# Gate and up of a SwiGLU with k as the outer loop, weights read in rows of 4 KB

### What is the reference?

```python
def swiglu(h, w_gate, w_up, w_down):
    return (jax.nn.silu(h @ w_gate) * (h @ w_up)) @ w_down

    h = x
    for l in range(DEPTH):
        h = h + hybrid_mixer(rms_norm(h, norm_mix_w[l]), w_in[l], ...)
        h = h + swiglu(rms_norm(h, norm_ffn_w[l]), w_gate[l], w_up[l], w_down[l])
    return rms_norm(h, norm_final_w)
```

### Which lines change?

The rows of w_gate and w_up are now read whole, in spans of 1024, 1024 and 768 columns: a post is one DMA of one matrix (rows of 4 KB, 3 KB in the last span), and there are 48 posts for gate and up in place of 44. TensorE goes through the 8 blocks of k in the outer loop and through all columns in the inner one. It holds gate in the lower and up in the upper 64 partitions of six banks (0 to 5), so that all six are complete only when the last k is through. Then silu, product, turn and copy go bank by bank, with the products with w_down of a bank behind each copy. w_down accumulates in bank 7 in place of 4, the sums in bank 6 in place of 5.

```diff
-    def pair_block(col, width, first, n):
-
-        rows = slice(first, first + n)
-        return tuple((wt[0].rearrange("(k p) n -> p k n", p=P)[:, rows, col:col + width], (at * width, (at + 1) * width))
-                     for at, wt in enumerate((w_gate, w_up)))
+    def row_block(wt, n, col=0, width=D):
+
+        return ((wt[0].rearrange("(k p) n -> p k n", p=P)[:, n, col:col + width], (0, width)),)
 
-    GROUPS = [(col, min(2 * WIDE, F - col)) for col in range(0, F, 2 * WIDE)]
+    SPANS = [(col, min(D, F - col)) for col in range(0, F, D)]
+    NGU = -(-F // T)
+    GROUPS = [min(T, F - u * T) for u in range(NGU)]
...
-    for col, width in GROUPS:
-        deep = 2 * WIDE // width
-        posts += [pair_block(col, width, k, deep) for k in HALF_ORDER[::deep]]
-        gu_done.append(len(posts))
-    NGU = len(GROUPS)
+    posts += [row_block(wt, k, col, width) for k in HALF_ORDER for col, width in SPANS for wt in (w_gate, w_up)]
...
-            sg = sb("sg", [P, 2, WIDE])
-            fn = sb("fn", [P, 2, WIDE])
+            sg = sb("sg", [P, 2, T])
+            fn = sb("fn", [P, 2, T])
...
-                act.wait_ge(block_done, NBLOCK + gu_done[u])
+                act.wait_ge(block_done, NBLOCK + DOWN_AT - 2 * len(SPANS) + 2 * (u * T // D + 1))
...
-                act.activation(sg[:, u % 2, 0:n], ps[:, 6 + u % 2, 0:n], ACT.Silu, scale=rstd[:, TT:TT + 1])\
+                act.activation(sg[UP, u % 2, 0:n], ps[LO, u, 0:n], ACT.Silu, scale=rstd[LO, TT:TT + 1])\
                     .then_inc(gate_act, 1)
...
-                copy(fT[:, first:first + n, :].rearrange("p (s i) n -> p i s n", s=2),
-                     ps[:, u % 2, 0:n * OWN].rearrange("p (i s n) -> p i s n", s=2, n=OWN))\
-                    .then_inc(fT_ready, 1)
+                copy(fT[:, u * T // P:u * T // P + n, :], bank8(u)[:, 0:n, :]).then_inc(fT_ready, 1)
...
-                dve.scalar_tensor_tensor(out=fn[:, u % 2, 0:n], in0=ps[:, 6 + u % 2, n:2 * n],
-                                         scalar=rstd[:, TT:TT + 1], in1=sg[:, u % 2, 0:n], op0=ALU.mult,
+                dve.scalar_tensor_tensor(out=fn[UP, u % 2, 0:n], in0=ps[UP, u, 0:n],
+                                         scalar=rstd[UP, TT:TT + 1], in1=sg[UP, u % 2, 0:n], op0=ALU.mult,
                                          op1=ALU.mult).then_inc(f_ready, 1)
...
-            for u in range(NGU):
-                past(pe, f_ready, u - 1)
-                width = GROUPS[u][1]
-                for at, k in enumerate(HALF_ORDER):
-                    i = (gu_done[u - 1] if u else GU_AT) + at * width // (2 * WIDE)
...
-                    for s, rows in enumerate((LO, UP)):
-                        last = pe.matmul(ps[rows, 6 + u % 2, 0:width].rearrange("p (two n) -> p two n", two=2),
-                                         hT[:, k, :], pair[:, at * width % (2 * WIDE) // width, :,
-                                                           s * width // 2:(s + 1) * width // 2],
-                                         start=at == 0, stop=at == KT - 1)
...
-            turn_f(NGU - 1)
-            for n in range(FT):
-                pe.wait_ge(fT_ready, n // HALF + 1)
-                both_halves(4, DOWN_AT + n, fT[:, n, :], n == 0, n == FT - 1)
+            for at, k in enumerate(HALF_ORDER):
+                pe.wait_ge(hT_ready, at // HALF + 1)
+                for span, (col, width) in enumerate(SPANS):
+                    i = GU_AT + 2 * (at * len(SPANS) + span)
+                    pair_loaded(pe, i)
+                    for lo in range(0, width, T):
+                        n = min(T, width - lo)
+                        for s, rows in enumerate((LO, UP)):
+                            last = pe.matmul(ps[rows, (col + lo) // T, 0:n], hT[:, k, :],
+                                             post_slot(i + s)[:, lo:lo + n], start=at == 0, stop=at == KT - 1)
+                            if lo + n == width:
+                                last.then_inc(block_done, 1)
+                if at == HALF:
+                    sum_halves(0)
+            for u in range(NGU + 1):
+                if u < NGU:
+                    turn_f(u)
+                if u > 0:
+                    pe.wait_ge(fT_ready, u)
+                    for n in range((u - 1) * T // P, min(u * T // P, FT)):
+                        both_halves(7, DOWN_AT + n, fT[:, n, :], n == 0, n == FT - 1)
             sum_halves(1)
```

More of the change, by code:

```diff
@@ L96, in hybrid_block @@
     NBLOCK = len(blocks)
-    def row_block(wt, n, col=0):
-        return ((wt[0].rearrange("(k p) n -> p k n", p=P)[:, n, col:col + D], (0, D)),)
-    def pair_block(col, width, first, n):
-        rows = slice(first, first + n)
-        return tuple((wt[0].rearrange("(k p) n -> p k n", p=P)[:, rows, col:col + width], (at * width, (at + 1) * width))
-                     for at, wt in enumerate((w_gate, w_up)))
+    def row_block(wt, n, col=0, width=D):
+        return ((wt[0].rearrange("(k p) n -> p k n", p=P)[:, n, col:col + width], (0, width)),)
     OUT_ORDER = [s * HALF + j for j in range(HALF) for s in range(2)]
-    GROUPS = [(col, min(2 * WIDE, F - col)) for col in range(0, F, 2 * WIDE)]
+    SPANS = [(col, min(D, F - col)) for col in range(0, F, D)]
+    NGU = -(-F // T)
+    GROUPS = [min(T, F - u * T) for u in range(NGU)]
     HALF_ORDER = [s * HALF + 2 * j + n for j in range(2) for s in range(2) for n in range(2)]
@@ L118, in hybrid_block @@
     GU_AT = len(posts)
-    gu_done = []
-    for col, width in GROUPS:
-        deep = 2 * WIDE // width
-        posts += [pair_block(col, width, k, deep) for k in HALF_ORDER[::deep]]
-        gu_done.append(len(posts))
-    NGU = len(GROUPS)
+    posts += [row_block(wt, k, col, width) for k in HALF_ORDER for col, width in SPANS for wt in (w_gate, w_up)]
     DOWN_AT = len(posts)
@@ L555, in turned_pair @@
         def turned_pair(s):
-            return ps[:, 1 + 2 * s, 0:WIDE].rearrange("p (j s n) -> p j s n", j=2, s=2)
+            return ps[:, (1, 6)[s], 0:WIDE].rearrange("p (j s n) -> p j s n", j=2, s=2)
         def slot_free(eng, i):
@@ L693, in load_post @@
                     dst = post_slot(i)
-                    if len(src.shape) == 3:
-                        dst = dst.rearrange("p (k n) -> p k n", k=src.shape[1])[:, :, lo:hi]
-                    sp_.dma_start(dst, src).then_inc(post_load(i), 16)
+                    sp_.dma_start(dst[:, lo:hi], src).then_inc(post_load(i), 16)
             load(0)
@@ L1076, in _ @@
                     .then_inc(squared, 1)
-            for u in range(NGU):
-                act.wait_ge(block_done, NBLOCK + gu_done[u])
-                n = GROUPS[u][1] // 2
+            for u, n in enumerate(GROUPS):
+                act.wait_ge(block_done, NBLOCK + DOWN_AT - 2 * len(SPANS) + 2 * (u * T // D + 1))
                 if u == 0:
@@ L1455, in _ @@
             dve.wait_ge(summed, 1)
-            dve.tensor_scalar(ms[:, TT:TT + 1], ps[:, 5, 0:1], 1.0 / D, EPS, ALU.mult, ALU.add).then_inc(ms_ready, 1)
+            dve.tensor_scalar(ms[:, TT:TT + 1], ps[:, 6, 0:1], 1.0 / D, EPS, ALU.mult, ALU.add).then_inc(ms_ready, 1)
             def f_copy(u):
                 dve.wait_ge(f_turned, u + 1)
-                first, n = (x // P for x in GROUPS[u])
-                copy(fT[:, first:first + n, :].rearrange("p (s i) n -> p i s n", s=2),
-                     ps[:, u % 2, 0:n * OWN].rearrange("p (i s n) -> p i s n", s=2, n=OWN))\
-                    .then_inc(fT_ready, 1)
-            for u in range(NGU):
+                n = GROUPS[u] // P
+                copy(fT[:, u * T // P:u * T // P + n, :], bank8(u)[:, 0:n, :]).then_inc(fT_ready, 1)
+            for u, n in enumerate(GROUPS):
                 dve.wait_ge(gate_act, u + 1)
                 past(dve, f_turned, u - 1)
-                n = GROUPS[u][1] // 2
-                dve.scalar_tensor_tensor(out=fn[:, u % 2, 0:n], in0=ps[:, 6 + u % 2, n:2 * n],
-                                         scalar=rstd[:, TT:TT + 1], in1=sg[:, u % 2, 0:n], op0=ALU.mult,
+                dve.scalar_tensor_tensor(out=fn[UP, u % 2, 0:n], in0=ps[UP, u, 0:n],
+                                         scalar=rstd[UP, TT:TT + 1], in1=sg[UP, u % 2, 0:n], op0=ALU.mult,
                                          op1=ALU.mult).then_inc(f_ready, 1)
@@ L1476, in _ @@
             for s, cols in enumerate(HALVES):
-                dve.tensor_tensor(x3[:, cols], ps[:, 4, cols], x2[:, cols], ALU.add).then_inc(x3_ready, 1)
+                dve.tensor_tensor(x3[:, cols], ps[:, 7, cols], x2[:, cols], ALU.add).then_inc(x3_ready, 1)
             dve.wait_ge(x3_ready, 2)
@@ L1480, in _ @@
             dve.wait_ge(summed, 2)
-            dve.tensor_scalar(ms[:, TT + 1:TT + 2], ps[:, 5, 1:2], 1.0 / D, EPS, ALU.mult, ALU.add)\
+            dve.tensor_scalar(ms[:, TT + 1:TT + 2], ps[:, 6, 1:2], 1.0 / D, EPS, ALU.mult, ALU.add)\
                 .then_inc(ms_ready, 1)
@@ L1835, in _ @@
                 for j in (2 * s, 2 * s + 1):
```

(27 more changed lines are left out.)

### What did one profiled run look like?

How to read it: one execution, slowest core, us unless ns; L and a number is a source line. 1 busy time by engine, 2 the same in 40 slices (tenths; PEclk the granted TensorE clock), 3 DMA queues, 4 the chain that set the end, 5 groups by cost and what they waited for, 6 DMA issues and landing times.

```text
span 547.0 us, 7442 instructions; the slowest of 8 cores (539.5 to 547.0 us)
## 1 busy us (share of the span) xinstructions
PE 481.1 (88%) x2822; PEld 354.6 (65%) x2822; DVE 244.2 (45%) x674; ACT 181.8 (33%) x306; POOL 132.3 (24%) x102
## 2 busy tenths in 40 slices
PE   1699999999889999999999777998499998999654
PEld 1578688888758888899999646777347632333111
DVE  1645657687968711477013655235952232011001
ACT  4538456576644233322331222233042321100000
POOL 5512213464852531144310102010400010000000
PEclk9989999999978999999999866899889999999998
DMA  7693237757561331112802692119568699999991
GB/s 204 156 267 82 81 87 184 173 142 194 156 148 30 93 100 40 40 40 77 270 1 78 169 331 78 34 49 311 186 186 314 191 286 324 301 318 320 337 341 61
DMA packets 69412, 92.72 MB, mean 170 GB/s; under 512 B 6145, under 2 KB 49266, under 8 KB 69378
## 3 DMA queue, kind: packets, MB, share of 16 engines
q1 hardware_dynamic: 69378, 92.27, 56.2%
HBM read 91.99 MB, written 0.26 MB: 169 GB/s over the span
## 4 chain that ended last, share of the span: by engine, by line
PE 68%; issue 15%; DVE 7%; SPq 3%; DMA 3%; ACT 2%; POOL 1%; POOLq 0%; DVEq 0%; ACTq 0%
PE ps L1519 23%; PE ps L1559 13%; PE ps L1537 11%; PE ps L1681 8%; PE ps L1490 4%; PE ps L1655 2%; DMA alog<-in_a_log 2%; PE ps L1604 1%; PE ps L1671 1%; PE ps L1664 1%; PE ps L1873 1%; DMA raw<-in_w_in 1%; PE ps L1507 1%; SPq L701 1%; PE ps L1619 1%
## 5 line engine op out<-in xcount | busy, mean ns | idle before, releaser
L755 POOL TENSOR_TENSOR w_lo<-raw,w_hi 128x1024 fp32r<-128x1024 f32 x22 | 55.9, 2542 | 95.9 <-ACT w_hi L868 95.9
L1519 PE MATMUL ps<-hl,w_hi 128*128 128x512 f32 x224 | 71.5, 399 | 1.0 <-DVE hl L1126 1.0
L1537 PE MATMUL ps<-w_hi,hl 128*128 128x256 f32 x280 | 52.7, 287 | 2.3 <-ACT vn L966 2.3
L1150 DVE SCALAR_TENSOR_TENSOR cv<-ps,prm,cv 128x511 f32<-128x511 f32 (+5 forms) x72 | 43.9, 614 | 16.1 <-ACT cv L899 14.0
L1519 PE MATMUL ps<-hl,ext_hi 128*128 128x512 f32 x160 | 49.8, 392 | 0.0
L1519 PEld LDWEIGHTS ps<-hl,w_hi 128*128 128x128 f32 x224 | 42.1, 191 | 10.7 <-POOL w_lo L755 1.2
L1537 PEld LDWEIGHTS ps<-w_hi,hl 128*128 128x128 f32 x280 | 43.8, 191 | 3.5 <-issue 3.3
L1519 PE MATMUL ps<-hl,w_lo 128*128 128x512 f32 x112 | 44.7, 399 | 0.0
L1537 PE MATMUL ps<-w_lo,hl 128*128 128x256 f32 x140 | 39.8, 284 | 0.0
L868 ACT ACTIVATE w_hi<-raw 128x1024 fp32r<-128x1024 f32 x25 | 26.5, 1060 | 28.3 <-PE ps L1537 16.4
L1519 PEld LDWEIGHTS ps<-hl,ext_hi 128*128 128x128 f32 x160 | 29.5, 188 | 5.9
(11 more groups left out here) (343 smaller groups left out, 911.0 us busy)
## 6 DMA issues: line engine op xcount, KB each, us to landing
raw<-in_w_in SPq DMA_DIRECT2D x40, 512.0 KB, 5.3
raw_ext<-in_w_in SPq DMA_DIRECT2D x12, 512.0 KB, 6.2
raw_head<-in_w_in SPq DMA_DIRECT2D x7, 512.0 KB, 5.0
raw_late<-in_w_in SPq DMA_DIRECT2D x5, 512.0 KB, 8.6
x_nat<-in_x SPq DMA_DIRECT2D x4, 512.0 KB, 7.3
spare<-in_w_in SPq DMA_DIRECT2D x4, 512.0 KB, 8.9
kv<-in_w_in SPq DMA_DIRECT2D x4, 512.0 KB, 7.0
raw_w<-in_w_in SPq DMA_DIRECT2D x4, 512.0 KB, 14.2
```

What stands on the lines that cost most here:

```text
L755: pool.tensor_tensor(split_of(n, 1), raw_of(n), split_of(n, 0), ALU.subtract)\
L1150: last = dve.scalar_tensor_tensor(out=cv[:, u % 2, tap:n], in0=src[:, 0:n - tap], scalar=prm[:, col:col + 1], in1=cv[:, u % 2, tap:n], op0 ...
L1519: last = pe.matmul(ps[:, bank, :], slot(b, wl, k * P, P), hl[:, k, xl, :], start=(k, n) == (0, 0), stop=(k, n) == (KT - 1, 2))
L1537: last = pe.matmul(dst(at), hl[:, k, xl, t * P:(t + 1) * P], slot(first + s, wl, n * WIDE, WIDE), start=(s, n, m) == (0, 0, 0) and at % 2 ...
```

### How fast was the old version?

| | |
|---|---|
| time, median of 3 runs | 552.65 us (551.2 to 553.36) |
| profiled execution, its own time | 548.73 us |
| span of its slowest core (core 0) | 547.0 us |
| spans of the 8 cores | 539.5 to 547.0 us |
| TensorE matmul busy | 481.1 us (88%) |
| VectorE busy | 244.2 us (45%) |
| ScalarE busy | 181.8 us (33%) |
| HBM read | 91.99 MB |

### What happened to the run time?

New time over old: 0.9932, so faster.

| | before | after |
|---|---|---|
| time, median | 553.0 us | 549.38 us |
| ratio to before, 95% interval | | 0.9932 [0.9913, 0.9952] |
| span of the slowest core in the profile | 547.0 us (core 0) | 547.8 us (core 2) |
| spans of the 8 cores in the profile | 539.5 to 547.0 us | 540.6 to 547.8 us |

What follows compares the result with a forecast made beforehand. The prediction took the weight transfers to bound the end: 4.6 us gained from the rate less 0.8 us for less fetched ahead gave 3.8 us, of which 3.5 was counted; forecast 549.1 us, range 546.0 to 552.8.

Steps and rivals of the forecast that it cites:

- That the transfers set the end: From 437 us DMA engines stay busy and TensorE waits for packets, so transfers set the end; the 8.7 us tail stays.
- The term of the rate: Between 437 and 500 us, 19.3 MB go at w_down's 331 GB/s, taking 58.4 us in place of 63: 4.6 us gained.
- The term against it: Up to 437 us, two gate and up posts carry 384 KB, not 512 KB: 0.26 MB, 0.8 us move into the full stretch.
- The silu chain behind the last k: Behind the last k, off the path: may delay the last copy a few us, but w_down in TensorE catches up.
- The strongest rival: At w_down, TensorE starts some 8 us later, slots free too late and transfers pause: about 556 us; slower given 0.11.

### Why was the prediction right, and which of its terms were off?

**The main cause.** On cores whose TensorE keeps its clock, the transfers of the weights set the end of this kernel, and rows of 4 KB are carried faster than rows of 2 KB: behind the first gate and up product 325 GB/s after against 310 before (means of 8 cores). With the rows put back to 2 KB in two transfers in place of one, k still outside, the rate was 309 GB/s and the time that of before (ratio 1.001 [0.998, 1.004]; the kernel after was not run beside it). With rows of 2 KB in as many transfers of the same size as after, the rate was 313 GB/s against 334 for the kernel after on the same chip, so it is not the number of transfers that sets it.

**That the transfers set the end.** The prediction said so from a DMA share of 1.0 and TensorE's waits for w_down. With 1.57 MB of weights not fetched and TensorE's work unchanged, cores with a mean clock of 0.94 or more ended 5.1 us earlier than those of the kernel after at equal clock (8.6 less 3.5, against before). At 327 GB/s the bytes are worth 4.8 us. So the step holds there.

**Where it does not hold.** The prediction took it to hold on every core, as its trace showed TensorE at 1.00 throughout the end. On chips where cores ran at a granted clock of 0.81, between the levels of 1.2 and 2.4 GHz, TensorE was at work up to the end of the product with w_down and waited for no transfer, the last of which had landed 8 to 11 us before (2.1 us on a core at 1.00), and leaving the 1.57 MB out changed nothing (mean span 553.39 us against 553.45). There before, after and the rows of 2 KB are equal (553.55, 553.45, 553.52 us). The slowest core sets the time, so on such a chip the change is worth nothing: the kernel after measured 1.006 [1.002, 1.010] of before. The rest of that 0.6% goes at least in part with the clock: the mean over the executions compared was 0.9134 after and 0.9165 before, and near 0.91 a span falls by 5.2 us per 0.01, which makes 1.6 of the 3.4 us. Whether the change itself lowers the clock stays open.
**The term of the rate.** It was put at 4.6 us, by taking w_down's 331 GB/s for all of gate and up. In the two profiles it measured 1.8 us: 0.60 MB more in 75 us, counted from the issue of the tenth transfer of gate and up, which comes 27 us ahead of their first product. In these first 27 us nothing was gained (307 GB/s before, 309 after), though they make up over a third of the 63 us that the sum took at 307: with rows of 2 KB the transfers of before were already at 326 GB/s in the last 13 of them, so row length is not what limits the queue at all times, and why was not looked into. Behind them gate and up reached 325 GB/s and not 331 (a quarter of their bytes comes in rows of 3 KB; whether that is the reason was not tried). All core spans at equal clock, 0.94 and above, put the whole change at 3.5 ± 0.4 us, and the timed difference was 3.6 us, beside 3.8 us forecast. So the outcome was met, but the profiled pair, at 1.5 us net (102.25 and 100.79 us from that issue to the end of w_down, means of 8 cores), does not by itself account for 3.6 us; one execution of each is too small a sample for that. With two such sizes for one change, and none of it left on a chip with the lower clock, it is in part luck that 3.6 us came so near to 3.8.

**The term against it.** Less fetched ahead, because transfers of the last 768 columns fill only three quarters of a slot: put at 0.26 MB, 0.8 us; measured 0.18 MB, 0.6 us in the 30 us ahead of the issue of the tenth transfer.

**The silu chain behind the last k.** Said to be off the path to the end; it is. On three of the eight cores the first product with w_down waited for its first copy, by 0.3 to 1.5 us, but on all eight the last one waited for its transfer. The first product with w_down came 40.6 us behind the first of gate and up (means of the cores), earlier than before (42.3 us), since the turns no longer stand between the groups: they took 2.1 us ahead of it before and 0.6 us after. The strongest rival, slots freed too late for w_down, did not occur: w_down's first transfer was issued 21.2 us behind the first gate and up product (30.9 us before; means of the cores), and the DMA share stayed at 1.00.

**What stays open.** With rows of 2 KB in single transfers of 512 KB the kernel was still 1.5 ± 0.3 us faster than before at equal clock, 0.94 and above; with rows of 2 KB in two transfers of 256 KB each it was not faster, on another chip. So row length is worth about 2.0 of the 3.5 us, and the other 1.5 us lie with fewer, larger transfers, the order in TensorE, or the neighbours' clocks; no run separates these.

### What carries over to other kernels?

When the DMA engines are busy to the end, look at the bytes of one row before the number of bytes: rows of 2 KB were carried at 309 to 313 GB/s here and rows of 4 KB at 325 to 334. Cutting rows further also means more DMAs to issue: with four of 128 KB in place of one of 512 KB, the issuing engine's 0.47 us for each held the queue to 272 GB/s, with the DMA engines no longer busy throughout. Ask also which engine is next in line: at a clock of 1.00 TensorE waited 10.8 us in all for w_down (mean of the cores), and at a granted clock of 0.81 it had lost that and set the end itself, so that a gain in the transfers was there on one chip and gone on another. Compare traces from a mark inside the stage, here the issue of one transfer, and spans at equal clock, when the stages ahead scatter by more than the change is worth.

### What did the hardware show that was not expected?

Cutting a transfer of 128 rows of 4 KB into two of 64 partitions each cost a quarter of the rate: 248 against 325 GB/s, with the DMA engines shown as busy (1.04). The way from the issue of the tenth transfer of gate and up to the end of w_down grew by 17 us. (The kernel after was not run beside it; the kernel before moved 309 GB/s there.) The Trainium skill, DMA: Bandwidth & Descriptors, "Rules for kernel authors", advises against two transfers to halves of the partitions because they serialize; the trace agrees with the advice, and shows a loss well beyond a mere lack of gain. The cause was not looked into.

The time from the issue of the tenth transfer of gate and up to the end of w_down repeats, at a clock of 0.81, to a few hundredths of a microsecond: 105.87 or 105.88 us in three different kernels (107.2 us on other cores), as each of them gives TensorE the same work and nothing else counts.

On the two chips where cores ran at 0.81, the clock went by pairs of cores (0 and 1, 2 and 3, 4 and 5, 6 and 7). In 59 of the 90 executions there some cores had a mean clock above 0.93; each time both cores of a pair had it, often beside a pair of the same die that did not.
